# Sixteen plain products among the queries, the turn of the picks in front of the last five, a store moved behind weight loads

## What was changed

`EARLY` goes from 6 to 8, so 28 hidden products are kept in place of 20, and with stage G's 12 as they were, the plain products of stage F go from 8 to 16. The order of F becomes two heads with no plain product in front of their scores, six with one, then five plain products, the turn ("t"), and five more. ScalarE's exponential of the gates stands two steps in front of the turn, and its copies of the turned picks follow at the turn. In stage A the store of the last key head is issued behind the two weight loads that followed it.

```diff
--- before.py
+++ after.py
@@ -48,18 +48,18 @@
 LEVELS = 6
 NPIECE = 8
 FILL = 12
-EARLY = 6
+EARLY = 8
 
 KEPT = (EARLY - 1) * G2
 PLAIN = KEPT - NTB
 BLOCKS = (0, 128, 256, 384, T - 128)
 NBL = len(BLOCKS)
 
-QUERY_ORDER = ("q q s q q q s q p s q q q s q p s q q p s q q q s q p s" + " p" * 4).split()
+QUERY_ORDER = ("q q s q q s" + " q q p s" * 6 + " p" * 5 + " t" + " p" * 5).split()
 F_STEPS = []
 for _step in QUERY_ORDER:
     F_STEPS.append((_step, sum(1 for kind, _n in F_STEPS if kind == _step)))
-F_PRODUCTS = [step for step in F_STEPS if step[0] != "s"]
+F_PRODUCTS = [step for step in F_STEPS if step[0] in "qp"]
 assert len(F_PRODUCTS) == KD + PLAIN and F_STEPS[-1] == ("p", PLAIN - 1)
 
 Y_PARTS = ((0, 4), (4, 8), (8, 12), (12, 14), (14, KD))
@@ -394,14 +394,21 @@
             loads(HPA + 2 * i + 1, 2)
             qk_store(2 * i, 0)
 
+        def v_store(i, u):
+            sp.wait_ge(S["silu_done"], 17 + 2 * i + u)
+            sp.dma_start(qkv_d[:, :, 16 + 2 * i + u, :].rearrange("n p c -> p n c"),
+                         sv[u][:, :].rearrange("p (n c) -> p n c", c=C)).then_inc(S[f"kept_sv{u}"], 16)
+
         peel(sp, H, qk_stores)
+        loads(HPA + 16, 2)
         qk_store(2 * H - 1, 1)
-        with loop(sp, 0, H // 2) as i:
+        v_store(0, 0)
+        loads(HPA + 17, 2)
+        v_store(0, 1)
+        with loop(sp, 1, H // 2) as i:
             for u in range(2):
                 loads(HPA + 16 + 2 * i + u, 2)
-                sp.wait_ge(S["silu_done"], 17 + 2 * i + u)
-                sp.dma_start(qkv_d[:, :, 16 + 2 * i + u, :].rearrange("n p c -> p n c"),
-                             sv[u][:, :].rearrange("p (n c) -> p n c", c=C)).then_inc(S[f"kept_sv{u}"], 16)
+                v_store(i, u)
         loads(HPA + 24, 2)
         sp.dma_start(dnc_out, tail[:, :, :, :]).then_inc(S["tails_kept"], 16)
         for u in range(2):
@@ -853,18 +860,26 @@
             act.wait_ge(S["piece_used"], P_F + 2 * j + 2)
             act.activation(halves(gl[k % 2][:, :]), both(j % 2), ACT.Gelu).then_inc(S[f"evacuated{j % 2}"], 1)
 
-        for j, (kind, n) in enumerate(F_PRODUCTS):
-            if (kind, n) == ("p", PLAIN - 2):
+        def turned():
+            act.wait_ge(S["pickT_ps"], 1)
+            flat = aux[:, :, :].rearrange("p a b -> p (a b)")
+            for x in range(3):
+                c = 128 * NBL * x
+                act.activation(idxT[x][:, 0:TP], flat[:, c:c + TP], ACT.Copy)
+                done = act.activation(idxT[x][:, TP:T], flat[:, c + 128 * NBL - TS:c + 128 * NBL], ACT.Copy)
+            done.then_inc(S["pickT_done"], 1)
+
+        turn_at = F_STEPS.index(("t", 0))
+        j = 0
+        for at_, (kind, n) in enumerate(F_STEPS):
+            if at_ == turn_at - 2:
                 act.wait_ge(S["shifted"], H)
                 act.activation(gate[:, :, :, :], gate[:, :, :, :], ACT.Exp).then_inc(S["gate_exp"], 1)
-            (query if kind == "q" else plain)(n, j)
-        act.wait_ge(S["pickT_ps"], 1)
-        flat = aux[:, :, :].rearrange("p a b -> p (a b)")
-        for x in range(3):
-            c = 128 * NBL * x
-            act.activation(idxT[x][:, 0:TP], flat[:, c:c + TP], ACT.Copy)
-            done = act.activation(idxT[x][:, TP:T], flat[:, c + 128 * NBL - TS:c + 128 * NBL], ACT.Copy)
-        done.then_inc(S["pickT_done"], 1)
+            if kind == "t":
+                turned()
+            elif kind != "s":
+                (query if kind == "q" else plain)(n, j)
+                j += 1
 
 
         def weigh(n, t0, u):
@@ -1853,14 +1868,6 @@
                                      start=True, stop=True)
             last.then_inc(S["score_ps"], 1)
 
-        j = 0
-        for kind, n in F_STEPS:
-            if kind == "s":
-                scores(n)
-            else:
-                product(HPF + j, 0, j % 2, EV_F[j % 2] + j // 2, by_halves(xp), 2, None if j else chunk_ready(1))
-                j += 1
-
         def turn():
             pe.wait_ge(S["pick_done"], 1)
             flat = aux[:, :, :].rearrange("p a b -> p (a b)")
@@ -1871,6 +1878,15 @@
                                         const("ident"))
             last.then_inc(S["pickT_ps"], 1)
 
+        j = 0
+        for kind, n in F_STEPS:
+            if kind == "s":
+                scores(n)
+            elif kind == "t":
+                turn()
+            else:
+                product(HPF + j, 0, j % 2, EV_F[j % 2] + j // 2, by_halves(xp), 2, None if j else chunk_ready(1))
+                j += 1
 
         def gmats(i):
             for b in range(2):
@@ -1895,7 +1911,6 @@
                           between=lambda t: unit(6 * c + AFTER.index(t)) if t in AFTER else None)
                     unit(6 * c + 5)
 
-        turn()
         pe.wait_ge(S["pickT_done"], 1)
         peel(pe, NTB // 2, gmats)
 
```

## The program it belongs to

```python
def trunk_layer(h, ...):
    mix, ... = token_mixers(rms_norm(h, norm1_g), ...)   # short conv + gated delta rule, one input projection
    h = h + mix
    return h + peer(rms_norm(h, norm2_g), peer_wq, peer_keys, peer_u, peer_v)

def peer(x, w_q, sub_keys, u_tab, v_tab):
    q = (x @ w_q).reshape(n, 8, 2, 128)                      # the query products
    s = jnp.einsum('nhpd,hpkd->nhpk', q, sub_keys)           # the scores, 8 heads x 2 halves x 128 keys
    top_s, top_i = lax.top_k(s, 16)
    ...                                                      # 16 x 16 candidates, the best 16 of them
    gate = jax.nn.softmax(best_s, axis=-1)
    hid = gelu(einsum('td,thkd->thk', xb, u_tab[ib]))        # 128 picked experts of 128 x 128 for each frame
    return einsum('thk,thkd->td', hid * gb, v_tab[ib])
```

## The kernel as it stood

| | |
|---|---|
| median of 3 runs | 5550.47 us (5548.95 to 5552.04) |
| the profiled execution | 5544.17 us, its span 5542.4 us |
| mean granted clock of TensorE | 0.988 |
| PE, PEld busy | 5392.0 us (97%), 5264.4 us (95%) |
| DVE, ACT, POOL busy | 2368.5 us (43%), 747.8 us (13%), 2774.2 us (50%) |
| chain that ended last | PE 84%, DVE 6%, issue 2% |

### Its profile

How to read it: one execution, slowest core, us unless ns; L and a number is a source line. 1 busy time by engine, 2 the same in 40 slices (tenths; PEclk the granted TensorE clock), 3 DMA queues, 4 the chain that set the end, 5 groups by cost and what they waited for, 6 DMA issues and landing times.

```text
span 5542.4 us, 97732 instructions
## 1 busy us (share of the span) xinstructions
PE 5392.0 (97%) x38756; PEld 5264.4 (95%) x38756; DVE 2368.5 (43%) x3919; ACT 747.8 (13%) x1667; POOL 2774.2 (50%) x1576
## 2 busy tenths in 40 slices
PE   8989999999999899899999999999999999999998
PEld 7989999999999799899999999999999999999997
DVE  6943332222521599784543333333333333333335
ACT  3420000101110100783000000000000000000001
POOL 3544444444555455234555555555555555555554
PEclk9999999999999999999999999999999999999999
DMA  3332222223342222454332222222222222222222
GB/s 107 99 96 72 76 75 86 94 88 117 120 157 104 78 85 78 146 174 166 133 112 93 93 101 93 93 101 93 101 93 93 101 93 93 101 93 101 93 93 92
DMA packets 229447, 564.32 MB, mean 102 GB/s; under 512 B 53520, under 2 KB 102928, under 8 KB 224016
## 3 DMA queue, kind: packets, MB, share of 16 engines
q1 hardware_dynamic: 229136, 559.46, 29.5%
HBM read 488.65 MB, written 70.74 MB: 101 GB/s over the span
## 4 chain that ended last, share of the span: by engine, by line
PE 84%; DVE 6%; issue 2%; ACT 0%; DMA 0%; DVEq 0%; POOL 0%; SPq 0%; ACTq 0%; POOLq 0%
PE ps L1599 79%; PE aux L1887 2%; PE aux L1726 2%; DVE sel L1412 0%; DVE ti L1368 0%; DVE mrall L1369 0%; DVE ti L1376 0%; DVE sel L1387 0%; DVE cand L1378 0%; DVE posu L1393 0%; DVE tv L1365 0%; DVE tv L1373 0%; PE aux L1795 0%; DVE oa L1437 0%; DVE posu L1386 0%
## 5 line engine op out<-in xcount | busy, mean ns | idle before, releaser
L594 POOL CAST wh<-wr 128x1024 fp32r<-128x1024 f32 x786 | 837.1, 1065 | 2667.8 <-PE ps L1599 1525.4
L596 POOL TENSOR_TENSOR wl<-wr,wh 128x1024 fp32r<-128x1024 f32 x786 | 1937.0, 2464 | 63.0
L1599 PE MATMUL ps<-xp,wh 128*128 128x288 f32 (+1 forms) x7488 | 1841.2, 327 | 21.9 <-DVE xp L294 19.8
L1599 PE MATMUL ps<-yp,wh 128*128 128x432 f32 (+1 forms) x6144 | 1614.4, 336 | 5.9 <-DVE yp L294 5.9
L1599 PE MATMUL ps<-xp,wl 128*128 128x288 f32 x4608 | 1348.0, 293 | 0.0
L1599 PEld LDWEIGHTS ps<-xp,wh 128*128 128x128 f32 x7488 | 1239.8, 188 | 45.9 <-issue 13.0
L1599 PE MATMUL ps<-yp,wl 128*128 128x288 f32 x4096 | 1207.5, 295 | 0.0
L1599 PEld LDWEIGHTS ps<-yp,wh 128*128 128x128 f32 x6144 | 1042.3, 188 | 27.1 <-DVE yp L294 6.1
L1599 PE MATMUL ps<-xh,wh 128*128 128x288 f32 x3360 | 1015.5, 302 | 24.9 <-DVE xl L986 16.6
L1599 PE MATMUL ps<-xl,wh 128*128 128x288 f32 x3360 | 995.1, 296 | 0.0
L1599 PE MATMUL ps<-xh,wl 128*128 128x288 f32 x3360 | 991.4, 295 | 0.0
(11 more groups left out here) (250 smaller groups left out, 3630.8 us busy)
## 6 DMA issues: line engine op xcount, KB each, us to landing
wr<-in_w SPq DMA_DIRECT2D x786, 512.0 KB, 3.2
gates_s<-gbuf SPq DMA_DIRECT2D x12, 3072.0 KB, 11.9
gtile<-gates_s SPq DMA_DIRECT2D x32, 1152.0 KB, 5.7
qkv<-qkv_s SPq DMA_DIRECT2D x9, 768.0 KB, 5.8
hid_s<-gl SPq DMA_DIRECT2D x20, 288.0 KB, 11.8
gl<-hid_s SPq DMA_DIRECT2D x20, 288.0 KB, 3.7
mg<-in_x SPq DMA_DIRECT2D x4, 1152.0 KB, 9.4
qkv_s<-lo SPq DMA_DIRECT2D x16, 288.0 KB, 3.0
```

Source lines behind the costliest of these rows:

```text
L594: pool.tensor_copy(wh[u][:, :, :], wr[u][:, :, :]).then_inc(S["hi_done"], 1)
L596: pool.tensor_tensor(wl[u][:, :, :], wr[u][:, :, :], wh[u][:, :, :].bitcast(F32), ALU.subtract).then_inc(S["lo_done"], 1)
L1599: mm_ = pe.matmul(two(out) if len(moving.shape) == 3 else out, weights[w][:, t, :], moving, start=first and t == tiles_[0] and not more, s ...
```

## A guess before measuring

TensorE was taken to set the time nearly everywhere. Stage F's 26.5 us plus stage A's 9 us, minus 2 us of small costs, gave 33.5 us saved, so 5517 us, range 5508 to 5531 us.

## Measured

The kernel needs nearly the same time, 0.49% less.

The changed kernel takes 5523.04 us (median of 5 runs, 5519.18 to 5525.19) against 5550.47 us before, a ratio of 0.9951 with a 95% interval from 0.9939 to 0.9962: 27.4 us less. The profiled execution took 5520.73 us, its span is 5518.9 us (5542.4 us before), its mean granted clock 0.991 (0.988 before). The two spans differ by 23.5 us and not by 27.4: the profiled execution before, at 5544.17 us, was 4.8 us shorter than the shortest of the five runs that the median of the kernel before comes from.

What follows compares the result with a forecast made beforehand.

Steps and rivals of the forecast that it cites:

- The main cause: End of stage F, at the turn: TensorE's 15.65 us wait for VectorE's last picks goes whole.
- Where the turn stands among the last products: Stage F: five products behind the turn, 63 us, cover ScalarE's copies (2.0 us) and the first one-hots.
- the term for the turn: End of stage F: TensorE's work at the lower clock around the turn goes, about 4 us beyond the idling.
- The spacing of the scores: Stage F: three products between scores remove one score step's 4.8 us wait for VectorE.
- The small costs: Stage F losses: 1 us for the six-multiplication form of eight products, 1 us for second scores waiting for their query's copy.
- the store in stage A: Stage A: TensorE's 6.5 us wait for GpSimd's split goes, plus 2 to 3 us of clock; about 9 us.
- the groups would give back the whole length of the eight products: Groups: TensorE is always busy at full clock, so eight departing products return about 12.6 us each.
- The rival: GpSimd's split starves in stage F, or read-back products cost 3 us at each of 16; about 5565 us; slower: 0.03.

## Afterwards

### Why the prediction was right, and where it missed

The forecast was 5517 us with a range of 5508 to 5531 us, and faster; the kernel takes 5523.04 us, 27.4 us less than before against a forecast of 33.5 us less. In what follows the turn is the 15 transposes of the picks that VectorE makes for the eight heads, and a product is one of the hidden products that the TensorE makes in stage F.

**The main cause, as forecast.** The kernel gets faster because TensorE, which sets the time, no longer stands for VectorE's last picks. Before, it stood 15.65 us at the turn; now three more products of 12.7 us stand in front of the turn, the picks are there 13.1 us before TensorE wants them, and it doesn't stand. With the turn moved three products earlier, and nothing else, it stood 21.41 us and the kernel took 5547.47 us, 0.9994 of the time before. So it isn't the number of plain products that counts, nor their being out of the groups, but what stands in front of the turn.

**Where the turn stands among the last products: as forecast, small.** The prediction counted 2.0 us for ScalarE's copies of the turned picks, which the products behind the turn would cover. With the turn behind all ten products exactly this wait came back, 2.01 us, and the kernel took 5527.05 us. The prediction had these products cover the first one-hots of VectorE too, at no price of its own, and they don't: the first one-hot product waited 1.07 us without any product behind the turn and 1.26 us in the changed kernel.

**Clock: the term for the turn as forecast, another one left out.** About 4 us were counted for work at the lower clock behind the turn. From the first scores to the groups, the time in which TensorE didn't stand was 592.4 us before and 687.9 us after with 101.5 us more work in it, so 6.0 us of slower work are gone. The prediction put the wait of 4.8 us for VectorE's reading of scores at 4.8 us alone, but the clock fell behind it too: 0.57 from 2156 to 2160 us, or 1.7 us. That leaves 4.3 us for the turn, where about 4 were forecast; its ten transposes took 2.40 us behind the wait and 1.26 us without one.

**The spacing of the scores, as forecast.** 4.8 us were counted for three products between two scores. With the old spacing put back and all else kept, the wait of 4.8 us returned and the kernel took 5528.85 us.

**The small costs, as forecast.** A product in the form of six shorter multiplications costs 12.7 us in stage F against 12.6 us in a group, about 0.8 us for eight where 1 us was counted, and the second scores, counted at 1 us as they come right behind their query, wait 0.85 us. Not counted: the waits for ScalarE's weighed one-hots grew from 3.4 to 4.3 us; with the order of stage F as before and the stores of stage A alone moved they were 4.2 us, so this isn't put down to the change. Stages F and G together came out 26.0 us ahead (8 x 12.6 us of products for 74.8 us of time) against 24.5 us forecast.

**Missed: the store in stage A, 9 us forecast, 3 us measured.** The step was that the wait of 6.5 us for GpSimd's split would go whole with its clock, as the last key head's store held the weight loads. It did hold them: GpSimd stood 12.56 us for them in the kernel before. But the first v head's store stood in front of the next pair of loads, before and after, and the prediction left it out. Before, it left at 298.74 us and the loads behind it, whose buffer GpSimd still held, at 303.20 us, so it cost nothing; in the changed kernel GpSimd is ready earlier and the store came later, the loads left at 305.63 us, behind the store at 305.18 us, GpSimd stood 8.87 us and TensorE 3.4 us. With the stores' part alone in the kernel before, the wait was 3.2 us, the stage 3.1 us shorter and the kernel took 5545.84 us against 5549.86 us. With the next loads moved ahead of the v head's store too, the wait vanished and the stage was 8.1 us shorter, with the whole kernel at 5517.53 us. So the size of the forecast fits both moves; the diff made one.

That the v head's store came later has a cause in the traces as well. ScalarE waited for VectorE's convolution of that head, and VectorE's steps took longer while GpSimd was splitting. In the kernel before, three steps of that convolution took 2.75 us for the first v head, while GpSimd stood, and 7.04 us for the next head, while it split:

```profile
295.00 2.75 DVE L1010 SCALAR_TENSOR_TENSOR cv<-cbuf,vec,cv 128x579 f32<-128x579 f32 x3
...
300.98 7.04 DVE L1010 SCALAR_TENSOR_TENSOR cv<-cbuf,vec,cv 128x579 f32<-128x579 f32 x3
```

In the changed kernel GpSimd no longer stood in that stretch, the three steps took 4.67 us for the first v head, and one step of the last key head 2.53 us in place of 0.46. That is read from the traces; no run changed GpSimd's work alone.

**Missed: the groups would give back the whole length of the eight products.** The reason given was that TensorE is busy in every microsecond there. They gave 97.0 us and not 8 x 12.6 = 100.8. Two waits on TensorE that the kernel before has not make up the difference: 2.1 us of "issue" in the last group, and 1.7 us for ScalarE at the third product of the first one, where the chain of waits leads over VectorE to the load of the gates:

```profile
2632.17 0.46 DVE L1489 COPY gl<-ps 128x288 f32<-128x288 f32 x1 [27.59 <-DMA gtile<-gates_s]
...
5439.65 0.40 PE L1614 MATMUL ps<-yp,wl 128*128 128x288 f32 x1 [2.13 <-issue]
```

The first shows in the traces of all five kernels with `EARLY = 8`, 1.65 to 2.13 us at the same place, a few multiplications into the last group; with `EARLY = 6` there is none or 0.5 us. It comes behind the end of TensorE's loop. The Trainium skill, "Runtime: NRT & Kernel Launch", "Instruction fetch mechanics", says that a taken branch to a place outside what is held stalls for a fetch. The trace agrees only as to the neighbourhood: the last branch of the loop, at 5434.01 us, is the one that isn't taken, the wait begins 3.5 us behind it, and no run here isolates it, so its cause stays open. The second is 0.5 to 2.5 us in these kernels and absent in the two with `EARLY = 6`. It follows the load of the gates: from issue to landing that load took 6.4 us where the wait was 0.5 us, 7.6 us in the changed kernel, 8.4 us where the wait was 2.5 us, and 5.5 and 5.6 us in the two kernels without the wait. Why the load takes longer was not tried.

The 33.5 us add up with what the two profiled spans differ by: 6.0 us too much for the store and 3.8 us too much for the groups, 1.5 us too little for stages F and G, and 1.7 us by which the start and the rest of the program, which the change doesn't touch, came out longer, make 23.5 us. The last two cancel, which is luck. The times of several runs differ by 27.4 us, with an interval of 21 to 34 us.

The rival, that GpSimd's split starves among the longer run of stores and that the read-back products are late at 3 us each, didn't come: the list of TensorE's waits has no other wait for GpSimd than the one of stage A, and in the two added groups it has no wait for the products read back.

### What to carry to other kernels

Where one engine sets the time and stands at one point for another, count the work that can be moved in front of that point against the lateness of what it waits for: here 38 us of products in front of a wait of 16 us took all of it with its clock, while the products behind the point took away another wait of 2 us. Once the wait is covered, more products in front gain nothing. Where a store is moved out of the way of loads in a queue that keeps its order, look at what stands in front of the *next* loads, what that waits for, and whether it was only hidden by the wait that is taken away; half of a cure in such a queue gives less than half of the gain (3 of 8 us).

### What the runs showed that was not expected

With the key head's store out of the way, the v head's store in front of the next loads cost more than the first move had gained: 5.1 us of stage A hang on the order of two entries in SyncE's queue (133.78 us from the key head's sum to the first multiplication with `gtok` behind the stage, and 128.65 us with the loads in front).

How long TensorE stays at the lower clock after a wait differs. Behind the wait of 15.65 us it was back at full speed some 11 us after it had begun again (the mean clock was 0.75 from 2226 to 2250 us), with 2 us more of idling in between; behind the longer wait of 21.41 us, with products right behind the turn, pairs of multiplications took 0.43 us again from 2230.49 us on, 4 us after it began. What came of the wait in clock was 4.3 us in the one and 2.1 us in the other.

Raising `EARLY` put 1.65 to 2.13 us of "issue" on TensorE at the end of its loop in all five traces, where the two with `EARLY = 6` have none or 0.5 us. Its cause is open.
